# Routing weight and gate multiplied in at the PSUM read, the first pick gathered with an add into the stream, and the modulation sums moved to other units

## The diff under test

Three parts. First, the sums of the eight modulation groups move to `MIX_SUMS` and into the `w_out` part. Second, each trip now multiplies its rows by routing weight and gate where DVE reads them from PSUM (before, ACT copied them); the weights are scattered by slot to `w_sorted` in DRAM and loaded for each trip, and the gate goes through DRAM to be spread over the partitions. Third, behind the trips, the first pick's gather adds its rows straight into `x_tok`; only the second pick lands in a buffer, and DVE adds it.

```diff
+    MIX_SUMS = [1, 3, 4, 5, 7, 8]
...
+            pool.wait_ge(tok_read, 4 * TT)
+            load_rows(0)
+            pool.dma_start(gate_d.ap().rearrange("o (k p) -> p (o k)", p=P), mods[:, 3, 2 * K:3 * K],
+                           allow_slow_non_contiguous=True).then_inc(gate_stored, 16)
+            pool.wait_ge(pick_ready, 1)
+            for a in range(TT):
+                for which in range(2):
+                    pool.indirect_dma_start(
+                        out=w_sorted.ap(), out_offset=bass.IndirectOffsetOnAxis(ap=slots_i[:, which, a:a + 1], axis=0),
+                        in_=pick_w[:, which, a:a + 1], in_offset=None).then_inc(w_stored, 16)
...
+            pool.wait_ge(gate_stored, 16)
+            pool.dma_start(gate_row[:], gate_d.ap().to_broadcast([P, D])).then_inc(row_ready, 16)
+            pool.dma_start(gain_row[:], final_norm.rearrange("(o d) -> o d", o=1).to_broadcast([P, D])).then_inc(row_ready, 16)
+            pool.wait_ge(w_stored, 16 * 2 * TT)
             pool.sem_inc(y_free, 1)
-            pool.wait_ge(tok_read, 4 * TT)
             trips = pool.value_load(table[0:1, 2, 0:1], min_val=1, max_val=MAX_TRIPS)
-            load_rows(0)
             with pool.Fori(0, trips) as i:
                 pool.wait_ge(ht_turned, i * 3 + 3)
                 load_rows(i + 1)
+                load_weights(i)
...
                     pool.indirect_dma_start(
-                        out=picked[:, a, which, :], out_offset=None, in_=y_sorted.ap(),
-                        in_offset=bass.IndirectOffsetOnAxis(ap=slots_i[:, which, a:a + 1], axis=0)
+                        out=picked[:, a, 1, :] if which else x_tok[:, a, :], out_offset=None, in_=y_sorted.ap(),
+                        in_offset=bass.IndirectOffsetOnAxis(ap=slots_i[:, which, a:a + 1], axis=0),
+                        compute_op=ALU.bypass if which else ALU.add
                     ).then_inc(picked_in[a], 16)
-            pool.wait_ge(row_ready, 2)
-            for a in range(TT):
-                pool.wait_ge(mix_done, a + 1)
-                nc.gpsimd.tensor_tensor(picked[:, a, 0], picked[:, a, 0], gate_row[:], ALU.mult).then_inc(gated, 1)
...
-                def y_copy(h):
-                    used(2 * EG + 2 * h + 1)
-                    if h == 0:
-                        act.wait_ge(y_free, i + 1)
-                    nc.scalar.activation(y_rows[:, 0, HALF * h:HALF * h + HALF], banks[:, 6 + h], ACT.Copy).then_inc(y_read, 1)
+                def move_tail(h):
...
+                def weigh(h):
+                    used(2 * EG + 2 * h + 1)
+                    if h == 0:
+                        dve.wait_ge(y_free, i + 1)
+                        dve.wait_ge(weights_in, i * 32 + 32)
+                        dve.wait_ge(row_ready, 32)
+                    half = slice(HALF * h, HALF * h + HALF)
+                    nc.vector.scalar_tensor_tensor(out=y_rows[:, 0, half], in0=banks[:, 6 + h], scalar=w_col[:, 0:1],
+                                                   in1=gate_row[:, half], op0=ALU.mult, op1=ALU.mult).then_inc(y_read, 1)
...
                 def add_tail(h):
                     dve.wait_ge(tail_moved, i * 2 + (h + 1))
-                    nc.vector.tensor_tensor(y_tail[0:WT, 0, HALF * h:HALF * h + HALF], banks[0:WT, (2, 5)[h]], y_moved[0:WT],
-                                            ALU.add).then_inc(tail_read, 1)
+                    nc.vector.tensor_tensor(y_moved[0:WT], banks[0:WT, (2, 5)[h]], y_moved[0:WT],
+                                            ALU.add).then_inc(tail_added, 1)
+                    dve.wait_ge(tail_added, i * 2 + (h + 1))
+                    nc.vector.scalar_tensor_tensor(out=y_tail[0:WT, 0, half], in0=y_moved[0:WT], scalar=w_tail[0:WT, 0:1],
+                                                   in1=gate_row[0:WT, half], op0=ALU.mult, op1=ALU.mult).then_inc(tail_read, 1)
...
-            def add_second(a):
-                dve.wait_ge(weighed, a + 1)
-                nc.vector.scalar_tensor_tensor(out=picked[:, a, 0], in0=picked[:, a, 1], scalar=pick_w[:, 1, a:a + 1],
-                                               in1=picked[:, a, 0], op0=ALU.mult, op1=ALU.add).then_inc(mix_done, 1)
             def add_stream(a):
-                dve.wait_ge(gated, a + 1)
-                nc.vector.tensor_tensor(x_tok[:, a], x_tok[:, a], picked[:, a, 0], ALU.add).then_inc(xo_ready, 1)
+                dve.wait_ge(picked_in[a], 32)
+                nc.vector.tensor_tensor(x_tok[:, a], x_tok[:, a], picked[:, a, 1], ALU.add).then_inc(xo_ready, 1)
...
-                    if l == 0 and u >= 2:
-                        mod_sum(FIRST + u - 2)
+                    if l == 0 and u in MIX_SUMS:
+                        mod_sum(FIRST + MIX_SUMS.index(u))
...
+                if l == 0:
+                    mod_sum(FIRST + 6)
                 for u in range(2, WOUT_U):
...
+                    if l == 0 and u == 2:
+                        mod_sum(FIRST + 7)
```

More of the change, by code:

```diff
@@ L185, in trunk_kernel @@
         assert first_at[3] >= area + 3 * 4 * K * T + 4 * 2 * J * P and first_at[5] + 4 * K * MC <= nc.sbuf_usable_end
-        ZEROS = 4 * MG
+        ZEROS = 4 * MG + 1
         assert HROWS % (HD * MG) == 0 and (HROWS - E * W) % (HD // 2 * MG) == 0
@@ L205, in trunk_kernel @@
         y_moved = place("y_moved", [P, HALF])
+        gate_row = place("gate_row", [P, D])
+        gain_row = place("gain_row", [P, D])
+        w_col = place("w_col", [P, 1])
+        w_tail = place("w_tail", [P, 1])
         xt_at = mods_end
@@ L228, in trunk_kernel @@
         picked = at("picked", [P, TT, 2, D], F32, raw_at)
-        gate_row = at("gate_row", [P, D], F32, raw_at + 32 * D)
-        gain_row = at("gain_row", [P, D], F32, raw_at + 36 * D)
-        diag = at("diag", [P, 2, K, P], F32, raw_at + 40 * D)
         mix = at("mix", [P, TT, D], F32, raw_at + 48 * D)
@@ L239, in trunk_kernel @@
         y_sorted = nc.dram_tensor("y_sorted", (HROWS, D), F32)
+        w_sorted = nc.dram_tensor("w_sorted", (HROWS, 1), F32)
+        gate_d = nc.dram_tensor("gate_d", (1, D), F32)
         banks = ctx.enter_context(nc.psum_tensor("banks", [P, 8, 512], F32))
@@ L343, in trunk_kernel @@
         tail_moved = sem("tail_moved")
+        tail_added = sem("tail_added")
         tail_read = sem("tail_read")
@@ L347, in trunk_kernel @@
         trips_over = sem("trips_over")
-        diag_ready = sem("diag_ready")
-        row_done = sem("row_done")
         row_ready = sem("row_ready")
+        gate_stored = sem("gate_stored")
+        pick_ready = sem("pick_ready")
+        w_stored = sem("w_stored")
+        weights_in = sem("weights_in")
         picked_in = [sem(f"picked_in{a}") for a in range(TT)]
-        weighed = sem("weighed")
-        mix_done = sem("mix_done")
-        gated = sem("gated")
         xo_ready = sem("xo_ready")
@@ L372, in trunk_kernel @@
         ys_v = y_sorted.ap().rearrange("(t w) d -> w t d", w=W)
+        ws_v = w_sorted.ap().rearrange("(t w) o -> w (t o)", w=W)
         FH = FB // 2
@@ L575, in _ @@
             gate_loads(1)
+            pool.dma_start(w_sorted.ap().rearrange("(p r) o -> p (r o)", p=HD),
+                           zeros[:, 0:HROWS // HD]).then_inc(zeros_stored, 16)
             pool.wait_ge(zeros_stored, 16 * ZEROS)
@@ L591, in load_rows, with load_weights @@
                 pool.dma_start(h_tail[0:WT], hs_v[P:W, bass.ds(i, 1), :]).then_inc(rows_in, 16)
+            pool.wait_ge(tok_read, 4 * TT)
[8 more added lines that the diff above has]
+                        in_=pick_w[:, which, a:a + 1], in_offset=None).then_inc(w_stored, 16)
+            def load_weights(i):
+                pool.dma_start(w_col[:], ws_v[0:P, bass.ds(i, 1)]).then_inc(weights_in, 16)
+                pool.dma_start(w_tail[0:WT], ws_v[P:W, bass.ds(i, 1)]).then_inc(weights_in, 16)
+            pool.wait_ge(gate_stored, 16)
+            pool.dma_start(gate_row[:], gate_d.ap().to_broadcast([P, D])).then_inc(row_ready, 16)
+            pool.dma_start(gain_row[:], final_norm.rearrange("(o d) -> o d", o=1).to_broadcast([P, D])).then_inc(row_ready, 16)
+            pool.wait_ge(w_stored, 16 * 2 * TT)
             pool.sem_inc(y_free, 1)
-            pool.wait_ge(tok_read, 4 * TT)
             trips = pool.value_load(table[0:1, 2, 0:1], min_val=1, max_val=MAX_TRIPS)
-            load_rows(0)
             with pool.Fori(0, trips) as i:
@@ L968, in trip @@
                     if j == 9:
-                        y_copy(0)
-                y_copy(1)
+                        move_tail(0)
+                move_tail(1)
                 if not tail:
@@ L986, in _ @@
             act.wait_ge(e_used, trips * EU + RAWS)
[L987 to L995, removed]
             def root(a):
@@ L1002, in root @@
                                      scale=1.0 / D).then_inc(oroot_ready, 1)
[L1004 to L1008, removed]
+            nc.scalar.activation(mix[:, 0, 0:1], eps[:], ACT.Sqrt).then_inc(table_in, 1)
             act.wait_ge(table_in, 1)
```

(28 more changed lines are left out.)

## The program it belongs to

```python
for l in range(DEPTH):                                   # DEPTH = 2
    shift, scale, gate = adaln(c, mix_mod_w[l], mix_mod_b[l])   # silu(c) @ w + b, 3072 columns
    h = rms_norm(x, mix_norm[l]) * (1.0 + scale) + shift
    x = x + gate * hybrid_mixer(h, ...)                  # w_in, two head groups, w_out
    shift, scale, gate = adaln(c, ffn_mod_w[l], ffn_mod_b[l])
    h = rms_norm(x, ffn_norm[l]) * (1.0 + scale) + shift
    f = swiglu(h, ...) if l % 2 == 0 else moe_swiglu(h, ...)
    x = x + gate * f
return rms_norm(x, final_norm)

def moe_swiglu(h, w_router, b_router, w1, w3, w2):
    vals, idx = lax.top_k(t @ w_router + b_router, 2)
    wts = jax.nn.softmax(vals, axis=-1)                  # two weights for each token
    for e in range(8):
        out = out + combine[:, e:e + 1] * swiglu(t, w1[e], w3[e], w2[e])
```

## Where the time went without the edit

| what | before |
|---|---|
| median of 3 runs | 1524.74 us |
| the profiled execution: its own time, its span | 1524.23 us, 1522.7 us |
| mean granted TensorE clock | 0.921 |
| busy over the span: PE, DVE, ACT, POOL | 88%, 58%, 43%, 33% |
| 110 to 230 us (units 2 to 9 of the mixer of layer 0): PE, DVE, POOL busy; clock | 101.1, 68.7, 104.4 of 120 us; 0.88 |
| 941 to 1483 us (the eight trips): PE, DVE, ACT busy; clock | 525.9, 374.0, 332.4 of 542 us; 0.97 |
| 1483 to 1522 us (behind the trips): PE, DVE, ACT, POOL busy | 2.8, 23.6, 14.2, 19.4 of 39 us |
| first and last of the 8 gathers issued | 1487.24 and 1496.07 us |

### Its profile

The page is one execution under the profiler, slowest core; times in us unless marked ns, Lnnn a source line. Parts: engine busy times, 40 slices in busy tenths (PEclk is TensorE's granted clock), DMA queues, the critical chain, the costliest instruction groups (busy, mean ns, idle before and its releaser), DMA issues.

```text
span 1522.7 us, 18722 instructions
## 1 busy us (share of the span) xinstructions
PE 1346.3 (88%) x6907; PEld 1148.3 (75%) x6908; DVE 885.7 (58%) x820; ACT 659.4 (43%) x649; POOL 500.1 (33%) x348
## 2 busy tenths in 40 slices
PE   6698789699999999898999972989999999999990
PEld 6567578478888878776688852969899898988970
DVE  4777364645344344437564543567675767678685
ACT  3362222332232312124723243556665656666563
POOL 1608880537888738892000004000000000000004
PEclk7699888799999999998999985999999999999995
DMA  9524452337788935552132046688877777999764
GB/s 339 169 85 157 139 165 76 97 92 220 248 236 266 253 105 177 158 177 89 65 102 83 1 166 227 200 273 293 284 262 255 259 263 243 337 325 336 271 210 170
DMA packets 219452, 299.68 MB, mean 197 GB/s; under 512 B 5677, under 2 KB 177957, under 8 KB 219413
## 3 DMA queue, kind: packets, MB, share of 16 engines
q1 hardware_dynamic: 198768, 222.31, 44.6%
q0 software_dynamic: 20224, 76.72, 15.5%
q10 hardware_dynamic: 420, 0.13, 0.0%
HBM read 271.87 MB, written 27.26 MB: 196 GB/s over the span
## 4 chain that ended last, share of the span: by engine, by line
PE 55%; POOL 24%; issue 10%; DVE 6%; ACT 2%; DMA 2%; POOLq 1%; ACTq 0%; DVEq 0%
PE banks L1573 11%; PE banks L1856 11%; PE banks L1574 10%; PE banks L1575 10%; POOL mod_buf L515 9%; POOL mod_buf L516 7%; PE banks L1858 4%; POOL mod_buf L521 2%; POOL mod_acc L522 2%; POOL mod_acc L519 2%; PE banks L1879 2%; PE banks L1880 2%; PE banks L1600 1%; DVE h_lo L1104 1%; POOL h_sorted L583 1%
## 5 line engine op out<-in xcount | busy, mean ns | idle before, releaser
L1442 DVE TENSOR_TENSOR e_lo<-e_raw,e_hi 128x3072 fp32r<-128x3072 f32 (+1 forms) x99 | 305.9, 3095 | 92.6 <-ACT e_hi L901 92.6
L1573 PE MATMUL banks<-h_hi,w_hi 128*128 128x512 f32 x672 | 274.2, 408 | 25.0 <-DVE h_lo L1104 14.4
L1040 DVE TENSOR_TENSOR w_lo<-raw,w_hi 128x2048 fp32r<-128x2048 f32 (+1 forms) x66 | 185.5, 2811 | 145.5 <-ACT w_hi L656 144.4
L1574 PE MATMUL banks<-h_lo,w_hi 128*128 128x512 f32 x672 | 268.8, 400 | 0.0
L1575 PE MATMUL banks<-h_hi,w_lo 128*128 128x512 f32 x672 | 268.2, 399 | 0.0
L901 ACT ACTIVATE e_hi<-e_raw 128x3072 fp32r<-128x3072 f32 (+1 forms) x99 | 251.8, 2560 | 17.4 <-PE banks L1880 14.9
L1856 PE MATMUL banks<-ht,e_hi 128*128 128x320 f32 x880 | 229.0, 348 | 1.2 <-DVE ht L1437 1.2
L656 ACT ACTIVATE w_hi<-raw 128x2048 fp32r<-128x2048 f32 (+1 forms) x66 | 117.4, 1779 | 215.4 <-PE banks L1575 195.8
L1858 PE MATMUL banks<-ht,e_lo 128*128 128x160 f32 x880 | 208.6, 237 | 0.0
L1573 PEld LDWEIGHTS banks<-h_hi,w_hi 128*128 128x128 f32 x672 | 131.1, 195 | 56.6 <-DVE w_lo L1040 11.5
L515 POOL TENSOR_TENSOR mod_buf<-mod_buf,silu_c 128x1536 f32<-128x1536 f32 x52 | 154.2, 2966 | 55.9 <-DVE w_lo L1040 46.9
(11 more groups left out here) (266 smaller groups left out, 2207.5 us busy)
## 6 DMA issues: line engine op xcount, KB each, us to landing
e_raw<-in_exp_w SPq DMA_DIRECT2D x68, 1536.0 KB, 6.8
mod_buf<-in_ffn_mod_w POOLq DMA_DIRECT2D x32, 768.0 KB, 5.0
raw<-in_dense_w SPq DMA_DIRECT2D x44, 512.0 KB, 5.2
raw<-in_w_in SPq DMA_DIRECT2D x20, 1024.0 KB, 5.1
e_raw<-in_exp_w SPq DMA_DIRECT2D x16, 1280.0 KB, 5.8
e_raw<-in_exp_w SPq DMA_DIRECT2D x16, 1024.0 KB, 7.5
mod_buf<-in_mix_mod_w POOLq DMA_DIRECT2D x20, 768.0 KB, 7.9
raw<-in_dense_w SPq DMA_DIRECT2D x16, 704.0 KB, 4.6
```

Source lines behind the costliest of these rows:

```text
L1040: nc.vector.tensor_tensor(w_lo[:, s, 0:n], raw[:, s, 0:n], w_hi[:, s % 2, 0:n].bitcast(F32), ALU.subtract).then_inc(lo_done, 1)
L1442: nc.vector.tensor_tensor(e_lo[:, j % RAWS, 0:E_SIZE[j]], e_raw[:, j % RAWS, 0:E_SIZE[j]], e_hi[:, j % HIS, 0:E_SIZE[j]].bitcast(F32), ALU ...
L1573: nc.tensor.matmul(ps, hi, x_hi, start=start, stop=False)
L1574: nc.tensor.matmul(ps, hi, x_lo, start=False, stop=False)
```

## A guess before measuring

The prediction took TensorE to set the pace in layer 0's mixer, stopping for GpSimd's sums, and the last picks' landing to bound the end. 1524.7 - 19 - 11 - 1 = 1493.7 us; predicted 1494 us, range 1484 to 1506 us.

## Measured

New time over old: 0.9834, so faster.

| what | before | after |
|---|---|---|
| median, first comparison | 1525.37 us (4 runs) | 1500.59 us (4 runs, 1498.86 to 1502.84) |
| ratio, 95% interval | | 0.9834 [0.9805, 0.9863] |
| the same kernel again, beside other runs of before | 1524.43 us (13 runs) | 1503.58 us (4 runs), 0.9872 [0.9849, 0.9895] |
| the profiled execution's own time, its span | 1524.23, 1522.7 us | 1500.73, 1499.2 us |
| mean granted TensorE clock | 0.921 | 0.931 |

The kernel is 21 to 25 us faster, at the weak end of what the forecast of 31 us allowed. The chain of waits of the kernel after gives the marks between the stages (start us, us, what); they answer to the earlier trace rows.

A forecast was written before the change was run, and what follows sets the result against it.

The forecast's parts named there:

- Mixer: Layer 0's mixer: nearly all of TensorE's 18.9 us in five waits for GpSimd's modulation sums go; -19 us.
- six sums over eight units, so GpSimd gets its time: Layer 0's mixer: six sums over eight units, two in the output projection, remove nearly all TensorE waits for GpSimd; -19 us.
- End: Behind the trips: the last addition may start as the last pair of picks lands, ending 12.9 us earlier less 2 us; -11 us.
- the 2 us allowed for gathers that add: Behind the trips: a gather that adds must read its target too, so 2 us are allowed for slower landings.
- Trips: In the trips: DVE takes on two PSUM reads each, roughly 1.5 us, and as much again with a tail; no cost.
- VectorE waits for the same matmuls anyway: In the trips: DVE is busy 374 of 542 us and waits for the same matmuls anyway, so no cost.
- First rows: The first rows are asked for slightly earlier; about 1 us gained.
- The rival: Behind the trips: four adding gathers cost some 9 us each against 1.3 plain; about 1528 us; chance of slower 0.03.

## Afterwards

### Why the prediction held, and which of its terms were mis-sized

**The main cause of the gain** is the mixer of layer 0. With nothing but the modulation sums moved the kernel took 1511.86 us against 1525.5 us, 13.6 us of a gain of 21 to 25 us; with everything but the sums it took 1517.76 us against 1524.43 us, 6.7 us. The sums, placed earlier, let GpSimd have its accumulator back sooner, and TensorE stood idle 20.0 us in the stretch of the mixer instead of 27.5 us and ran at a granted clock of 0.92 instead of 0.90.

**Mixer: -19 us forecast, -11 to -12 us in the traces.** The forecast read 18.9 us of waits for GpSimd's sums and said that nearly all would go. The direction was right and this size was the largest miss. The step that failed was counting the sums against the units (six sums over eight units, so GpSimd gets its time) instead of placing them. The first sum moved one unit forward, but the second stayed behind unit 3: GpSimd idled 13.2 us for it, and TensorE waited 7.7 us for a later group. With that one sum put behind unit 2 the wait vanished and the kernel took 1491.34 us, even under the forecast. A second wait was new: 4.3 us (6.6 us in a second trace) at the seam of input and output projection, where VectorE's last four subtractions took 4.94 and 3.43 us beside GpSimd instead of 2.71 and 1.54 us. And one term was missing on the good side: with fewer stops the granted clock of the stretch rose from 0.90 to 0.92 (of 2.4 GHz), worth 4.8 us of busy time, and to 0.96 with the second sum behind unit 2, worth 9.1 us. TensorE's idle time fell by only 7.5 us against the 19 us forecast; that the term came as near as 12 us is due to the clock, which the forecast did not have.

**End: -11 us forecast, about -7 us measured** (39.8 to 33.0 us, and 32.6 us in a second trace). That the last addition would start as the picks land was right, and so were the 7.3 us from it to the end. The mis-sized term was the 2 us allowed for gathers that add: the last picks landed 21.4 us behind the first gather instead of 15.2 us, 6.2 us more. Some 3 us of it is issue on GpSimd (1.54 to 2.01 us for a gather that adds, 0.96 to 0.99 us for a plain one), the rest is landing; with plain gathers alone the last picks landed at 15.2 us again. The output stores, which now run beside the last gathers, can have a part in the last 2.2 us, hardly in the rest. The Trainium skill, page "Collectives: The Full Stack", section "The bandwidth ceiling: the fold count and why AG ≠ RS ≠ AR", says of the reduce step of a collective, an addition in the DMA path, that it needs two source reads for one write; that fits a slower landing here (8.6 against 5.3 us behind the last issue), but no run isolated the second read. Yet plain gathers with both additions on VectorE shortened the end by only 2.7 us more: there VectorE needs 3.8 us a tile and is slower than the transfers.

**Trips: no cost forecast, about 2 us measured** (542.0 to 543.6 and 544.0 us). The step "VectorE waits for the same matmuls anyway" left out what stands behind that wait. VectorE does have idle time, but in a trip without a tail its closing signals now stand behind its wait for the trip's last matmul, and TensorE needs one of them to begin the next trip: three stops of 0.4 us. With the signals ahead of that wait the stops were gone, and two trips that follow one without a tail (the third and the eighth) took 71.3 us instead of 71.8 us, 1.1 us in all. The eight trips took 540.2 us in that one trace; the other 2 us lie in trips whose length differs by as much between two traces of one kernel, so their cause stays open.

**First rows: -1 us forecast, -0.5 and -1.1 us in two traces.** This agrees.

The rival, adding gathers handled almost row by row at 9 us each, didn't come about; each costs 0.6 to 1 us more to issue. Its price was added up wrongly too: 1493.7 + 4 x (9 - 1.3) gives 1524.5 us, not 1528 us.

The sum was off by 6 us in the first comparison (24.8 us against 31 us) and by 10 us in the second (20.9 us); 1500.59 us lies in the range given, and 1503.58 us does too. Part of the nearness may be luck: in the first trace 4.7 us of the gain came from a stretch that the change doesn't touch, and the second trace doesn't have them.

### What to carry to other kernels

- When a sum or signal frees another engine's only buffer, place it by the time that engine is ready, not by counting: draw both engines' intervals. One position in a list was worth 9 to 12 us here.
- A wait that is removed on a pacing engine can give more than its length, since the granted clock rises with it, and less, since the next engine in line (here VectorE, held up beside GpSimd) was hidden behind it. Look for what was ready just before the removed wait ended.
- When work moves to an engine with idle time, look at what stands behind it in that engine's order: signals that another engine waits for go ahead of the new wait.

### What the runs showed of the hardware that wasn't expected

- An indirect gather that adds into SBUF takes GpSimd 1.54 to 2.01 us to issue for 128 rows of 4 KB; a plain one takes 0.94 to 1.04 us, and once each 1.19 and 1.33 us. Four adding and four plain gathers, in turn, landed within 21.4 us, eight plain ones within 15.2 us.
- A subtraction of VectorE with both inputs in SBUF, which takes 0.68 us alone, ended 0.55 to 0.56 us behind the end of a GpSimd multiplication that ran beside it, whenever it had begun: 213.43 behind 212.87 us (3.43 us long), 215.68 behind 215.13 us (3.41 us), 223.10 behind 222.54 us (1.54 us), 200.56 behind 200.01 us (1.53 us). By these four it waits for the multiplication's end rather than running slower.
- The same 730 matmuls of a stretch of 170 to 196 us were busy 168.2, 163.3 and 159.0 us at a mean granted clock of 0.90, 0.92 and 0.96, with 27.5, 20.0 and 11.0 us of idle time in it. The kernels differ there only in where eight small sums and VectorE's addition of the gate stand.
- At the end of a trip without a tail TensorE stops 2.3 us for the transposes' input, and the granted clock is at 0.50 (1.2 GHz) for some 7 us soon after: from 1337 to 1343.6 us before, over transposes and a few matmuls, and from 1319.4 to 1326.1 us after, over matmuls alone, which there run 0.43 us apart instead of 0.23 us. In the trace after, TensorE stops a second time, for 1.1 us, just before. The fourteen matmuls from 1320.0 us on take 6.1 us there, where they would take 3.2 us at 0.23 us each.
- One execution can be 4.7 us faster than its like over a stretch of 615 us with the same code and nearly the same instructions (611.1 against 615.4 to 615.9 us in seven other traces). A stage compared in one trace of each kernel needs a second trace before a few us of it are explained.
